# RWKV-7 low-rank products issued in pairs over the two row halves of the array, and the last two projection groups exchanged

**Profiler page.** How to read it: one execution, slowest core, us unless ns; L and a number is a source line. 1 busy time by engine, 2 the same in 40 slices (tenths; PEclk the granted TensorE clock), 3 DMA queues, 4 the chain that set the end, 5 groups by cost and what they waited for, 6 DMA issues and landing times.

```text
span 2458.4 us, 59385 instructions; the slowest of 8 cores (2432.3 to 2458.4 us)
## 1 busy us (share of the span) xinstructions
PE 2115.0 (86%) x23560; PEld 1307.4 (53%) x23560; DVE 1663.3 (68%) x3344; ACT 1265.9 (51%) x2659; POOL 107.2 (4%) x213
## 2 busy tenths in 40 slices
PE   0627675898988999999999999988999999989877
PEld 0425453655555565656565666556565656654433
DVE  3387888867575776868595958575686859584513
ACT  1344544555464656656574747464665657462302
POOL 1100000011210000000000000111100000000000
PEclk9859686899999999999999999999999999999989
DMA  9949495899999695867468665999997746843563
GB/s 238 246 144 284 132 301 156 230 225 232 219 206 255 168 243 139 215 191 206 137 176 228 161 179 145 227 231 243 207 251 179 201 135 170 208 130 109 158 172 107
DMA packets 266531, 478.50 MB, mean 195 GB/s; under 512 B 25184, under 2 KB 76256, under 8 KB 265696
## 3 DMA queue, kind: packets, MB, share of 16 engines
q1 hardware_dynamic: 239008, 419.65, 59.4%
q0 software_dynamic: 25168, 52.97, 14.7%
q10 hardware_dynamic: 2080, 2.10, 0.3%
HBM read 450.23 MB, written 86.51 MB: 218 GB/s over the span
## 4 chain that ended last, share of the span: by engine, by line
PE 50%; DMA 18%; DVE 13%; ACT 13%; SPq 3%; issue 3%; POOL 0%; DVEq 0%; ACTq 0%; POOLq 0%
PE PS L108 50%; DMA wbf<-wbf 11%; ACT L80 4%; DMA wbf<-wts 4%; DVE FFN L91 3%; DMA FFN<-ada_w 2%; ACT E L80 2%; SPq L1913 2%; ACT RX L80 2%; ACT SG L80 1%; DVE RX L88 1%; DVE NST L91 1%; DVE NSQ L88 1%; DMA P<-ident 1%; DMA xend<-FFN 1%
## 5 line engine op out<-in xcount | busy, mean ns | idle before, releaser
L108 PE MATMUL PS<-H,wbf 128*128 128x512 bf16 x2816 | 680.1, 383 | 36.8 <-ACT SG L80 20.7
L108 PE MATMUL PS<-HBF,wbf 128*128 128x256 bf16 x3456 | 431.8, 281 | 58.4 <-DMA wbf<-wbf 32.4
L108 PEld LDWEIGHTS PS<-H,wbf 128*128 128x128 bf16 x2816 | 248.5, 98 | 322.4 <-issue 56.9
L108 PEld LDWEIGHTS PS<-HBF,wbf 128*128 128x128 bf16 x3456 | 331.8, 100 | 128.2 <-DMA wbf<-wbf 36.5
L108 PE MATMUL PS<-FFN,wbf 128*128 128x512 bf16 x1408 | 327.1, 383 | 13.3 <-DVE FFN L91 11.0
L88 DVE TENSOR_TENSOR FFN<-SG,PS 128x512 bf16<-128x512 f32 x176 | 120.5, 685 | 160.7 <-PE PS L108 154.6
L108 PEld LDWEIGHTS PS<-FFN,wbf 128*128 128x128 bf16 x1408 | 135.3, 99 | 163.1 <-DVE FFN L91 11.9
L83 ACT CAST RX<-PS 128x384 bf16<-128x384 f32 (+1 forms) x160 | 71.4, 447 | 225.4 <-PE PS L108 225.4
L108 PEld LDWEIGHTS PS<-RX 64*64 64x64 bf16 x6144 | 125.9, 110 | 114.6 <-issue 53.1
L108 PE MATMUL PS<-RX 64*64 64x64 bf16 (+1 forms) x6144 | 159.1, 194 | 30.2 <-DVE RX L88 22.7
L100 DVE CAST RX<-PS 128x384 bf16<-128x384 f32 (+1 forms) x160 | 82.7, 517 | 146.2 <-PE PS L108 145.9
(11 more groups left out here) (207 smaller groups left out, 3610.5 us busy)
## 6 DMA issues: line engine op xcount, KB each, us to landing
wbf<-wbf SPq DMA_DIRECT2D x1088, 256.0 KB, 6.4
wbf<-wts POOLq DMA_DIRECT2D x202, 256.0 KB, 10.7
FFN<-ada_w SPq DMA_DIRECT2D x96, 512.0 KB, 7.9
xmid<-XO SPq DMA_DIRECT2D x16, 1024.0 KB, 8.0
FFN<-xmid SPq DMA_DIRECT2D x64, 256.0 KB, 7.7
xend<-FFN SPq DMA_DIRECT2D x32, 256.0 KB, 10.6
XN<-xend SPq DMA_DIRECT2D x8, 1024.0 KB, 11.3
XO<-xend SPq DMA_DIRECT2D x8, 1024.0 KB, 12.3
```

The lines of the kernel that those rows point to most:

```text
L108: return self.on(self.eng.matmul(*a, **k))
```

**Timings so far.**

- time, median of 3 runs: 2493.71 us (2466.51 to 2545.09)
- profiled execution, span of its slowest core: 2458.4 us
- spans of the 8 cores: 2432.3 to 2458.4 us
- TensorE (PE) busy: 2115.0 us, 86%
- weight loads (PEld) busy: 1307.4 us, 53%
- VectorE (DVE) busy: 1663.3 us, 68%
- ScalarE (ACT) busy: 1265.9 us, 51%
- chain that ended last: PE 50%, DMA 18%, DVE 13%, ACT 13%
- records of the low-rank products on PE: 192, 59.3 us busy

**Reference program.**

```python
ps = (pc + (prev - pc) * mu).astype(jnp.float32)
r, k, v, wl, al, gl = jnp.split(ps, [...], axis=-1)
w = -jax.nn.softplus(-(w0 + jnp.tanh(wl) @ w_up)) - 0.5   # 64 x 384
decay = jnp.exp(-jnp.exp(w))
a = jax.nn.sigmoid(a0 + al @ a_up)                        # 64 x 384
...
k = k * (1.0 + (a - 1.0) * k_a)
```

**Patch.** The `a` products are issued right behind the `w` products, one pair per 128 columns: `w` reads partitions 0 to 63 and writes bank 2, `a` reads 64 to 127 and writes bank 3. Two pairs go at tick 6 and one at tick 8; there were two `w` products at tick 6, one at tick 8 and three `a` products at tick 10. Projection 24 (chunk 8) now comes at tick 8, and 22 and 23 (chunks 6 and 7) at tick 10. The waits, the halo columns and the evictions follow.

```diff
-CI_PROJ = {0: (25, 26), 1: (19, 20), 3: (21, 16), 4: (17, 18), 7: (22, 23), 10: (24,)}
-PAIRS = ((9, 10), (3, 4), (5, 0), (1, 2), (6, 7), (8,))
+CI_PROJ = {0: (25, 26), 1: (19, 20), 3: (21, 16), 4: (17, 18), 8: (24,), 10: (22, 23)}
+PAIRS = ((9, 10), (3, 4), (5, 0), (1, 2), (8,), (6, 7))
+HALO_AT = (0, 2, 4, 6, 8, 9)
...
                 pe.wait_ge(*c_dve.of("p", s, 0))
+                pe.wait_ge(*c_dve.of("p", s, 2))
                 pe.wait_ge(*c_act.of("tw", s))
                 for hp in range(2):
-                    last = pe.matmul(pb(2, TB, hp * TB), WAUP[0:64, hp * 128:hp * 128 + 128], P[0:64, 9, :], start=True, stop=True)
-                last.then_inc(*c_pe.up("w01", s))
-            if t == 7:
-                pe.wait_ge(*c_dve.of("p", s, 2))
+                    pe_lora(pe, hp, hp * TB)
+                    last = pe_lora_a(pe, hp, hp * TB)
+                last.then_inc(*c_pe.up("wa01", s))
             if t == 8:
                 pe.wait_ge(*c_act.of("w01", s))
-                pe.matmul(pb(2, TB), WAUP[0:64, 256:384], P[0:64, 9, :], start=True, stop=True).then_inc(*c_pe.up("w2", s))
+                pe.wait_ge(*c_act.of("a01", s))
+                pe_lora(pe, 2, 0)
+                pe_lora_a(pe, 2, 0).then_inc(*c_pe.up("wa2", s))
             if t == 10:
-                pe.wait_ge(*c_act.of("w2", s))
-                pe.wait_ge(*c_dve.of("p", s, 7))
-                for hp in range(3):
-                    o = pb(2, TB, hp * TB) if hp < 2 else pb(3, TB, TB)
-                    last = pe.matmul(o, WAUP[64:128, hp * 128:hp * 128 + 128], P[64:128, 9, :], start=True, stop=True)
-                last.then_inc(*c_pe.up("a", s))
+                pe.wait_ge(*c_act.of("a", s))
             if t == 15:
-                pe.wait_ge(*c_act.of("a", s))
+                pe.wait_ge(*c_dve.of("p", s, 8))
                 pe.wait_ge(*c_dve.of("rk", s))
...
             for i, ch in enumerate(CI_PROJ.get(t, ())):
-                pe_project(pe, s, ch, pb(3 if t in (1, 4, 7, 10) else 2, TB, i * TB))
+                pe_project(pe, s, ch, pb(2, TB, TB) if t == 8 else pb(3 if t in (1, 4, 10) else 2, TB, i * TB))
             yield
+
+    def pe_lora(pe, hp, o):
+        return pe.matmul(pb(2, TB, o), WAUP[0:64, hp * 128:hp * 128 + 128], P[0:64, 9, :], start=True, stop=True)
+
+    def pe_lora_a(pe, hp, o):
+        return pe.matmul(pb(3, TB, o), WAUP[64:128, hp * 128:hp * 128 + 128], P[64:128, 9, :], start=True, stop=True)
...
-        act.wait_ge(*c_pe.of("w01", s))
+        act.wait_ge(*c_pe.of("wa01", s))
         for hp in range(2):
             last = act.activation(EN[:, hp, :], pb(2, TB, hp * TB), AF.Tanh, bias=HB[l][:, 4 + hp:5 + hp], scale=0.5)
         last.then_inc(*c_act.up("w01", s))
+        for hp in range(2):
+            last = act.activation(AA[:, hp, :], pb(3, TB, hp * TB), AF.Tanh, bias=HB[l][:, 7 + hp:8 + hp], scale=0.5)
+        last.then_inc(*c_act.up("a01", s))
+        yield
+        yield
+        act.wait_ge(*c_pe.of("wa2", s))
+        act.wait_ge(*p_pe.of(s, 24))
+        act.activation(EN[:, 2, :], pb(2, TB), AF.Tanh, bias=HB[l][:, 6:7], scale=0.5).then_inc(*c_act.up("w2", s))
+        act.activation(AA[:, 2, :], pb(3, TB), AF.Tanh, bias=HB[l][:, 9:10], scale=0.5).then_inc(*c_act.up("a", s))
+        scaled(4, pb(2, TB, TB))
+        yield
         yield
         act.wait_ge(*p_pe.of(s, 23))
-        scaled(4, pb(3))
-        yield
-        act.wait_ge(*c_pe.of("w2", s))
-        act.activation(EN[:, 2, :], pb(2, TB), AF.Tanh, bias=HB[l][:, 6:7], scale=0.5).then_inc(*c_act.up("w2", s))
-        yield
-        yield
-        act.wait_ge(*p_pe.of(s, 24))
         scaled(5, pb(3))
-        act.wait_ge(*c_pe.of("a", s))
-        for hp in range(3):
-            last = act.activation(AA[:, hp, :], pb(2, TB, hp * TB) if hp < 2 else pb(3, TB, TB), AF.Tanh, bias=HB[l][:, 7 + hp:8 + hp], scale=0.5)
-        last.then_inc(*c_act.up("a", s))
```

More of the change, by code:

```diff
@@ L1009, in scaled @@
         def scaled(k, bk):
-            o = 2 * k
+            o = HALO_AT[k]
             n = len(PAIRS[k])
@@ L1029, in halo_out @@
             act.wait_ge(*c_act.of("mp", s, PAIRS[k][-1]))
-            act.copy(MPH[:, 2 * k:2 * k + n].unsqueeze(2), MP[k % 2][:, 0:n, 256:257]).then_inc(*c_act.up("ho", s, k))
+            act.copy(MPH[:, HALO_AT[k]:HALO_AT[k] + n].unsqueeze(2), MP[k % 2][:, 0:n, 256:257]).then_inc(*c_act.up("ho", s, k))
         yield
@@ L1074, in act_ci @@
         halo_out(5)
-        act.wait_ge(*c_dve.of("p", s, 8))
+        act.wait_ge(*c_dve.of("p", s, 7))
         if s:
@@ L1466, in dve_ci @@
         yield
-        shift(4, pb(3))
-        yield
         yield
@@ L1471, in dve_ci @@
         dve.tensor_scalar(flat(EN), flat(EN), 0.5, 0.5, ALU.mult, ALU.add).then_inc(*c_dve.up("en5", s))
+        shift(4, pb(2, TB, TB))
         yield
+        yield
+        shift(5, pb(3))
         dve.wait_ge(*c_act.of("a", s))
-        shift(5, pb(3))
         for hp in range(3):
@@ L1917, in sync_program @@
                 sp.wait_ge(*a_pe.of("i", s))
-                sp.wait_ge(*c_pe.of("a", s))
+                sp.wait_ge(*c_pe.of("wa2", s))
                 small(1)
```

**Effect.** Run time went up by 0.75%.

The changed kernel took 2483.07 us (median of 22 runs), the kernel before 2464.88 us (22 runs). The ratio is 1.0075, with a 95% interval of 1.006 to 1.009: about 18 us slower. In some executions the cores of one die run at a lower granted clock and take longer: the medians in this document count such executions, the ratios leave them out, and the profiled execution of the changed kernel was one (cores 0 to 3), so both kernels are compared on core 4.

What follows compares the result with a forecast made beforehand. The prediction took TensorE to bound the kernel. Of 13 us saved by overlap it counted 10 us, the rest lost in other waits, off 2466 to 2494 us: 2475 us, range 2443 to 2505.

Steps and rivals of the forecast that it cites:

- TensorE bounds the kernel there: Middle stretch, where the change acts: TensorE busy 569.6 of 600 us, so a shorter queue should shorten the time.
- The low-rank products take about 3.1 us a block: The w and a products on TensorE, run alone before the change: about 3.1 us a block, sixteen blocks 50 us.
- The halves overlap in a staggered form: Paired w and a products: five slots for two pairs, three for the single one; 2.3 us a block, 13 us saved.
- What moves costs little: Work moved around the pairs: ScalarE's two tanh of a, 0.85 us, precede the next pair, which starts 3.4 us after the first.
- the strongest opposite case: Pairs wait for the a tanh and earlier fourth shift, 2 us per block, no overlap: 32 us more, 2510 us.
- The last projections only change places: The last projections in TensorE's order, moved by the change: they only change places; no cost was given.

**Why the time rose where a small gain was forecast.**

The main cause of the measured outcome is a wait that came one tick too early. The second products of the pairs write PSUM bank 3, so TensorE must wait until the fourth token shift has read it, and that wait moved from tick 7 of the thread to tick 6, where VectorE's order has that very shift. With this wait alone moved in the kernel before, the time rose from 2461.62 to 2497.08 us, a ratio of 1.0146, 36 us. The trace of the changed kernel shows it in every block: 16 waits, 34.1 us in all on core 4, 1.80 us each in a steady block, where before there was one of 4.9 us. Behind the wait TensorE's granted clock also fell in 8 of the 13 later blocks of that core, for about 1.5 us more each, and in none before. With the pairs issued behind the next 16 projection matmuls instead, and nothing else changed, the wait was gone from every block but the first and the kernel was faster than before (ratio 0.9961, 0.9932 to 0.999).

The account: +36 us for the wait (measured alone, with what the clock cost behind it), +7 us for projections 22 and 23 leaving tick 7 (measured alone), and -24 us for the overlap (1.49 us in the timeline of a block, times 16) make +19 us; measured were 0.75% of 2464.88 us, 18 us. The sum agrees better than its terms are known: the two measured ones are uncertain by 4 to 5 us each, and the third is read from the timeline, where the overlap's worth as time came out smaller (13 us in place of 20, below).

Point by point:

- *TensorE bounds the kernel there, so a shorter queue shortens the time unless another wait takes the gain.* Held in the main. It was busy for 569.6 of 600 us, and each 1.80 us of idle time came through: the chain of the work that ended last runs from the shift into TensorE. The time saved came through at least in part: with both products of a pair put in the same half, 20 us of TensorE's time by the timeline, the kernel took about 13 us more (5 to 21).
- *The low-rank products take about 3.1 us a block.* Right: 1.06, 0.63 and 1.49 us, 3.18 us.
- *The halves overlap in a staggered form, 2.3 us a block in place of 3.1, 13 us in all.* That the halves overlap was right, the form and the size were not: there is no stagger, two pairs take four record slots and not five, the single pair two and not three. The pairs take 1.06 and 0.63 us, 1.49 us less than before, 24 us in all. The Trainium skill, page "TensorE: Matmul & The Clock Gate", Part 3 on packing small matmuls, says that matmuls whose operands lie in different row groups of the array overlap. The trace agrees: eight f32 records in 1.06 us in two halves, 1.92 us in one. The same part of the Trainium skill says that matmuls start strictly in program order. With two `w` products issued ahead of two `a` products that would leave six record slots and not four, since the first `a` could not start before the second `w`, and six records took 1.49 us before; measured were 1.07 us, so here the measurement decides against it.
- *What moves costs little.* This is the step that failed: the wait for the shift was put at nothing and cost 36 us alone. Only ScalarE's tanh was priced, as hidden by 3.4 us of other work, and rightly: the second pair waited for it in no steady block. The shift that frees bank 3 was named only in the strongest opposite case, with 2 us a block, and that price was right. It should have stood in the sum: the shift and the products had the same tick in both orders, so nothing could hide VectorE's work. The diff shows it, and the timeline of before would have. There, on core 4, the fourth shift begins 0.86 us after the products had begun, and waiting for work that starts later than oneself is idle time:

```profile
1173.79 1.13 PE L108 MATMUL PS<-P,WAUP 64*128 64x256 f32 x4
1174.65 0.87 DVE L91 SCALAR_TENSOR_TENSOR P<-PS,OMU,RY 128x256 f32<-128x256 f32 x2
```

- *The last projections only change places.* Wrong too, a smaller term: with the moved tanh it is 0.6 us a block. The 1.85 us of matmuls that left tick 7 had hidden a cast between two scan steps; moved alone, they made the kernel before 0.3% slower.
- *The opposite case: the waits cost 2 us a block with no overlap, 32 us slower.* It had the wait right, but joined it to no overlap at all. With the full overlap the loss was 18 us.

A small gain, about 10 us, was forecast, and 18 us of loss came. That 2475 us lies within 8 us of the measured 2483.07 us is luck: the sum started from 2466 to 2494 us, read from three times of the kernel before, whose median over 22 is 2464.88 us.

**What to carry to other kernels.**

When a product moves to another PSUM bank, or goes earlier, list who must have read that bank, and look at where that reader stands in its own engine's order: a reader in the same tick was a bare wait here, though TensorE was busy for 569.6 of 600 us. Price each wait that a diff moves with the start times in the trace of before, and put it into the sum, not into the tail. And matmuls are also the cover of the small round trips beside them: before moving some, see which step they hide, and give the later place to work that was itself waiting, as putting the pairs behind 16 projection matmuls did here (ratio 0.9961 in place of 1.0075).

**What the runs showed that was not expected.**

**The clock can fall after a short wait.** Windows, core 4, after, around two of these waits of 1.80 us (busy us of TensorE, weight loads, VectorE, ScalarE and GpSimd, then the granted clock, the DMA share and GB/s):

```profile
905.00:914.24 9.24, 7.44 (x150) 5.10 (x149) 5.19 (x11) 4.78 (x13) 0.49 (x1) 1.00 0.92 252
914.24:920.00 5.76, 5.76 (x74) 4.31 (x75) 1.36 (x3) 0.87 (x2) 0.00 (x0) 0.70 0.99 244
914.24:931.13 16.89, 16.27 (x256) 10.37 (x256) 6.94 (x14) 5.47 (x14) 0.49 (x1) 0.90 0.82 213
...
1040.00:1045.00 5.00, 3.26 (x66) 2.40 (x65) 2.43 (x6) 2.41 (x6) 0.00 (x0) 1.00 0.98 299
1045.06:1060.43 15.37, 14.75 (x257) 9.41 (x257) 6.94 (x14) 5.47 (x14) 0.00 (x0) 1.00 0.63 180
```

Behind the first wait the mean is 0.70, between the two levels of 1.2 and 2.4 GHz, and the eight records take 1.96 us (914.24 to 916.20); behind the second the clock stays at 2.4 GHz and they take 1.06 us. The way from the pairs of tick 6 to the pair of tick 8 (the third and the fifth line) takes 16.89 us in the first block and 15.37 us in the second, 1.5 us apart. Measured in this way in the 13 blocks behind the first three, this happened in 8 of 13 on core 4 (16.89 to 17.26 us at a mean clock of 0.90, the others 15.36 or 15.37 us at 1.00), and in 7, 4 and 3 of 13 on cores 5, 6 and 7. In the kernel before the clock was 1.00 there in all 13 blocks of each of these four cores, and so it was on core 4 with the pairs behind the 16 projection matmuls, where the wait is gone. With the early wait alone it fell in 10 of 13 on core 4 (17.90 us and more in place of 16.39 us), some 17 us in all.

So such a wait costs its 1.80 us and, in a good part of the blocks, about 1.5 us more. That is the likely reason why the wait alone, 27 us of idle time more ahead of the products on core 4, cost 36 us of time. Why the clock fell behind some of these waits and not behind others isn't shown.

**The two halves don't wait for each other's place in the queue.** Two `w` products and then two `a` products took 1.07 us, the same as alternated (1.06 us), and two records were under way within the first 0.1 us. With all four in one half they took 1.92 us.
